# Row statistics behind the residue, four inverse steps on VectorE, the sample's inverse on GpSimd, an earlier copy of values

**Profiler page.** How to read it: one execution, slowest core, us unless ns; L and a number is a source line. 1 busy time by engine, 2 the same in 40 slices (tenths; PEclk the granted TensorE clock), 3 DMA queues, 4 the chain that set the end, 5 groups by cost and what they waited for, 6 DMA issues and landing times. The chain is left out here.

```text
span 945.8 us, 19463 instructions; the slowest of 8 cores (923.1 to 945.8 us)
## 1 busy us (share of the span) xinstructions
PE 796.9 (84%) x7102; PEld 716.5 (76%) x7102; DVE 602.3 (64%) x1326; ACT 467.5 (49%) x1301; POOL 396.2 (42%) x1044
## 2 busy tenths in 40 slices
PE   0564985998999999998888898767987799999994
PEld 0554884887888888887777887657764699999994
DVE  5765675666877776875577755935456376655555
ACT  3463764463666466556555634025431455553331
POOL 0631047577777867788778874134000000000000
PEclk9986998897999899999899999866988699999997
DMA  5615444463343344334635454563010865555531
GB/s 167 193 35 119 115 100 87 91 125 91 94 101 89 82 115 121 102 94 94 156 85 152 137 158 101 161 204 95 1 34 6 266 192 188 182 185 177 181 105 45
DMA packets 129832, 114.19 MB, mean 121 GB/s; under 512 B 69293, under 2 KB 111957, under 8 KB 129738
## 3 DMA queue, kind: packets, MB, share of 16 engines
q1 hardware_dynamic: 110154, 110.60, 41.8%
q10 hardware_dynamic: 19584, 2.36, 1.7%
HBM read 93.28 MB, written 21.48 MB: 121 GB/s over the span
## 5 line engine op out<-in xcount | busy, mean ns | idle before, releaser
L1675 POOL TENSOR_TENSOR a_lane_t<-a_lane_a,a_lane_n 128x60 f32<-128x60 f32 (+24 forms) x511 | 169.6, 332 | 118.4 <-DMA a_lane_a<-scratch_at_lanes 79.3
L175 PE MATMUL a_product<-a_h_hi,a_w_hi 128*128 128x384 f32 (+4 forms) x544 | 198.5, 365 | 5.5 <-ACT a_row L1432 3.9
L1677 POOL TENSOR_TENSOR a_lane_n<-a_lane_n,a_lane_t 128x60 f32<-128x60 f32 (+24 forms) x511 | 178.7, 350 | 40.0
L176 PE MATMUL a_product<-a_h_lo,a_w_hi 128*128 128x384 f32 (+4 forms) x544 | 181.1, 333 | 0.0
L177 PE MATMUL a_product<-a_h_hi,a_w_lo 128*128 128x384 f32 (+4 forms) x544 | 180.8, 332 | 0.0
L175 PEld LDWEIGHTS a_product<-a_h_hi,a_w_hi 128*128 128x128 f32 x544 | 109.7, 202 | 16.1 <-ACT a_row L1432 4.5
L2589 DVE TENSOR_TENSOR c_w_lo<-c_raw,c_w_hi 128x1024 fp32r<-128x1024 f32 x64 | 78.4, 1226 | 65.0 <-ACT c_w_hi L2534 65.0
L176 PEld LDWEIGHTS a_product<-a_h_lo,a_w_hi 128*128 128x128 f32 x544 | 110.2, 203 | 0.0
L177 PEld LDWEIGHTS a_product<-a_h_hi,a_w_lo 128*128 128x128 f32 x544 | 109.8, 202 | 0.1
L1065 DVE SCALAR_TENSOR_TENSOR a_row<-a_pre,a_taps,a_row 128x384 f32<-128x384 f32 (+2 forms) x156 | 94.2, 606 | 10.0 <-ACT a_row L1432 5.7
L2534 ACT ACTIVATE c_w_hi<-c_raw 128x1024 fp32r<-128x1024 f32 x64 | 67.5, 1055 | 45.7 <-PE c_product L177 39.4
(11 more groups left out here) (282 smaller groups left out, 1714.4 us busy)
## 6 DMA issues: line engine op xcount, KB each, us to landing
c_raw<-in_w_ff SPq DMA_DIRECT2D x64, 512.0 KB, 4.5
a_lane_a<-scratch_at_lanes SPq DMA_DIRECT2D x72, 128.0 KB, 3.2
a_x<-in_x SPq DMA_DIRECT2D x16, 512.0 KB, 4.6
a_own_landed<-in_w_own SPq DMA_DIRECT2D x10, 512.0 KB, 5.4
a_raw<-in_w_kv SPq DMA_DIRECT2D x9, 512.0 KB, 6.1
k_kc<-scratch_proj SPq DMA_DIRECT2D x18, 256.0 KB, 4.2
a_vc<-scratch_proj SPq DMA_DIRECT2D x18, 256.0 KB, 4.2
scratch_proj<-a_row SPq DMA_DIRECT2D x8, 576.0 KB, 3.5
```

The source lines that it names most:

```text
L175: pe.matmul(out, w_hi, x_hi, start=first, stop=False)
L176: pe.matmul(out, w_hi, x_lo, start=False, stop=False)
L1675: pool.tensor_tensor(term, left, right, ALU.mult).then_inc(s["lane_steps"], 1)
L1677: pool.tensor_tensor(here, here, term, ALU.add).then_inc(s["lane_steps"], 1)
```

**Starting point.**

| | us |
|---|---|
| median of 3 runs (948.14 to 951.71) | 948.43 |
| the profiled execution | 948.59 |
| its span, slowest core (core 1); others 923.1 to 941.1 | 945.8 |
| PE, PEld busy | 796.9, 716.5 |
| DVE, ACT, POOL busy | 602.3, 467.5, 396.2 |
| GpSimd's inverse steps, 2 x 511 instructions, busy | 169.6 + 178.7 |

**Task.**

```python
A = jnp.where(strict, beta[..., :, None] * kk * decay, 0.0)
T = A + jnp.eye(chunk, dtype=A.dtype)
W = lax.linalg.triangular_solve(T, (beta * jnp.exp(G))[..., None] * k, left_side=True, lower=True, unit_diagonal=True)
U = lax.linalg.triangular_solve(T, beta[..., None] * v, left_side=True, lower=True, unit_diagonal=True)
...
def step(S, xs):
    W_c, U_c, qk_c, qd_c, kd_c, gt_c = xs
    u = U_c - jnp.einsum('bhck,bhkv->bhcv', W_c, S)
    o = jnp.einsum('bhck,bhkv->bhcv', qd_c, S) + jnp.einsum('bhij,bhjv->bhiv', qk_c, u)
    S = gt_c[..., None, None] * S + jnp.einsum('bhck,bhcv->bhkv', kd_c, u)
    return S, o
```

**Modification.** In the first stage VectorE computes the row statistics of tile p+4 after the residue and before the take-over, and their shift at the end of the period; ScalarE's root follows in the same period and the normalisation in the next. The left keys come after the residue. The first four steps of each inverse, which touch a single column group, become one instruction each on VectorE, placed behind the update; GpSimd waits for them and does steps 4 to 30. The sample tile's inverse goes the same way (four steps on VectorE one period earlier, the others on GpSimd in the last period). In the second stage ScalarE splits seven rows of the output weights, squares queries and copies values, and then computes all probabilities of tile 0. Tile 0 keeps all its steps on GpSimd.

```diff
@@ lane_steps
+        if t == 0:
+            return 2 * (j - EMPTY)
+        return 2 * (SMALL - 1 - EMPTY + (SMALL - 1 - SHARES) * (t - 1) + j - SHARES)
+    def lane_started(t, j=SHARES):
+        return SHARES * (t - 1) + j
@@ VectorE
+        def first_inverse_steps(t):
+            dve.wait_ge(s[f"lanes_in{t % 2}"], by(t // 2, LANES_IN))
+            for j in range(SHARES):
+                here = lane_n[:, t % 2, 0, j + 1:SMALL]
+                if lane_started(t, j):
+                    dve.wait_ge(s["lane_started"], lane_started(t, j))
+                dve.scalar_tensor_tensor(here, lane_a[:, t % 2, j, j + 1:SMALL], lane_n[:, t % 2, 0, j:j + 1], here,
+                                         ALU.mult, ALU.add).then_inc(s["lane_started"], 1)
@@ VectorE, period
             slot(p - 1, 2)
-            if q is not None:
-                statistics(q)
-            if q is not None:
-                norm_shift(q)
             if f is not None:
                 strengths(f)
                 decayed_keys(f)
-                left_keys(f)
             if t is not None:
                 residue(t)
+            if f is not None:
+                left_keys(f)
             if p and norm_tile(p - 1) is not None:
                 norm_gain(norm_tile(p - 1))
                 norm_rows(norm_tile(p - 1))
+            if q is not None:
+                statistics(q)
             if t is not None:
                 take_over(t)
...
             if t is not None:
                 update(t)
+            if f:
+                first_inverse_steps(f)
+            if t is not None:
+                scale_state(t)
...
             if t is not None:
                 new_state(t)
+            if q is not None:
+                norm_shift(q)
@@ VectorE, own_period (last period)
-            if last:
-                last_inverses(0, 9)
             copy_pair_rows(t)
-            if last:
-                last_inverses(9, 14)
...
             update(t)
+            if f is not None:
+                first_inverse_steps(f)
+            scale_state(t)
@@ ScalarE, period
-            if q is not None:
-                rstd(q)
+            if p and norm_tile(p - 1) is not None:
+                normalise(norm_tile(p - 1))
             if p - 1 in ROWS:
                 silus(p - 1)
...
-            if q is not None:
-                normalise(q)
...
             slot(p, 1)
+            if q is not None:
+                rstd(q)
@@ GpSimd
-            for j in range(0 if t else EMPTY, SMALL - 1):
+            if t:
+                pool.wait_ge(s["lane_started"], lane_started(t))
+            for j in range(SHARES if t else EMPTY, SMALL - 1):
...
+        inverses(SAMPLE)
@@ ScalarE, second stage
-        for i in range(0, 5):
+        for i in range(0, 7):
             split_wo(i)
         act.wait_ge(s["consts_set"], 4)
-        probabilities(0, range(0, 4))
         square_queries(0)
         copy_values(0)
-        split_wo(5)
-        probabilities(0, range(4, HEADS))
+        probabilities(0, range(HEADS))
         query_norms(0)
-        split_wo(6)
```

More of the change, by code:

```diff
@@ L72 @@
 WO_ORDER = (4, 5, 6, 7, 0, 1, 2, 3)
-SAMPLE, LAST_STEPS = TILES - 1, 2 * (SMALL - 1)
+SAMPLE = TILES - 1
 X_AT, KC_AT, MASKS_AT, AT_AT = 131072, 151232, 159936, 164544
@@ L264, in keys_stage @@
     rel = u[0:HEADS, :, :].rearrange("p h c -> p (h c)")[:, 0:REL]
-    last_term = pre[:, 0, 0:80]
     banks = [m.ps(f"product{p}") for p in range(2)]
@@ L276, in keys_stage @@
     gate_in_done kc_in0 kc_in1 kc_in2 vc_in gate_full gates_copied cum_full cum_copied gb_full decay_done end_copied gate_exps k_turned k_summed k_logged
-    k_norms beta_done kd_done kk_full at_done v_turned v_done at_out lanes_in0 lanes_in1 lane_steps nn_out
+    k_norms beta_done kd_done kk_full at_done v_turned v_done at_out lanes_in0 lanes_in1 lane_steps lane_started nn_out
     nn_in even_turned r_full r_copied x_full x_done ks_full rn_first rn_done y_head_full y_head_copied low_full
     low_done y_full u_done s_scaled snew_full state_done masks_copied rel_full rel_copied rel_out skew_out
-    bias_in sample_in last_steps last_ks last_rn_first last_rn last_nn_out last_nn_in last_y last_u last_scaled last_snew
+    bias_in sample_in last_ks last_rn_first last_rn last_nn_out last_nn_in last_y last_u last_scaled last_snew
     last_state""".split()
@@ L431, in lane_steps @@
     def lane_steps(t, j=SMALL - 1):
-        return 2 * ((SMALL - 1) * t + j - EMPTY)
+        if t == 0:
[3 more added lines that the diff above has]
+        return SHARES * (t - 1) + j
     def lane_step(t, j):
@@ L500, in store_last_inverses @@
         def store_last_inverses():
-            sp.wait_ge(s["last_steps"], LAST_STEPS)
+            sp.wait_ge(s["lane_steps"], lane_steps(SAMPLE))
             columns = io["nn_lanes"][1].rearrange("(c q) l r -> q l c r", q=SHARES)
@@ L1177, in update, with scale_state @@
             dve.tensor_tensor(new_u(t)[:, :, :], heads4(one1, HD), across(neg_beta[:, t % 3, :], HD), ALU.mult).then_inc(s["u_done"], 1)
+        def scale_state(t):
             dve.tensor_tensor(state_after(t)[:, :, :], state_before(t)[:, :, :], across(e_end[:, t % 3, :], HD), ALU.mult).then_inc(s["s_scaled"], 1)
@@ L1295, in own_period @@
                 left_keys(f)
-            if last:
-                last_inverses(14, 19)
             residue(t)
@@ L1302, in own_period @@
             if last:
-                last_inverses(19, 25)
+                last_residue()
             take_over(t)
@@ L1308, in own_period @@
                 copy_gates(ahead)
-            if last:
-                last_inverses(25, SMALL - 1)
             update(t)
+            if f is not None:
+                first_inverse_steps(f)
+            scale_state(t)
             if ahead is not None:
                 copy_sums(ahead)
-            if last:
-                last_residue()
             new_state(t)
```

**Outcome.** The edit saved 3.4% of the run time.

The changed kernel took 917.9 us (median of 6 runs, 916.0 to 937.49); the kernel before, run beside it, 951.44 us (median of 6). The ratio is 0.9662, 95% interval 0.9622 to 0.9702: 3.4% faster, about 32 us. The forecast was 924 us. One of the six, 937.49 us, was an execution in which the cores of one die ran at a lower clock; the ratio leaves such runs out.

The account below looks back on a forecast made before the run. TensorE was taken to run most of the time, held each period by a wait that VectorE sets, with GpSimd's inverse a second limit. 948.4 - 16 - 6 - 2 = 924 us, range 908 to 941.

Parts of the forecast that it names:

- 16 us in the steady periods: First stage: TensorE's waits for VectorE's residue mostly vanish, 28 us at most, 16 credited because GpSimd's inverse also limits.
- 6 in the last one: Last period of the first stage: sample's 54 steps move to GpSimd, its solution comes about 6 us sooner.
- 2 in the second stage: Second stage: values copied ahead of the exponentials cut TensorE's 7.1 us wait; 2 us credited, as VectorE's bias work follows.
- the 2.7 us: First stage, per tile: eight GpSimd inverse instructions become four on VectorE, saving GpSimd 2.7 us for 0.9 us of VectorE.
- The way to a slower kernel: First stage: late lanes stall VectorE about 1 us in 17 periods; with late sample inverse 957 us; chance of slower 0.06.

**Why the prediction was right, and where it was wrong.**

The forecast was 924 us and the kernel took 917.9. The direction and roughly the size were right, but its terms were not: 16 us in the steady periods, 6 in the last one, 2 in the second stage, none in the ramp, in which the pipeline fills up to the update of tile 0. Measured, as medians over the cores, were 7.1, 8.5, -1.8 and 14.4 us. That the sum came near was luck.

**Main cause, first half: the ramp.** The row statistics of tile p+4 stood in VectorE's in-order stream ahead of the gain and shift of tile p+3, and in the first periods their rows had not landed. In one such period VectorE waited 5.40 us for them and TensorE 10.33 us for rows whose inputs were ready; with the statistics behind, TensorE waited 2.66 us. The late statistics alone took 17.5 us off the kernel and brought the ramp from 168.2 to 151.6 us; with them taken out of the full change the ramp was 169.6 us and the kernel 15.8 us slower. Confined to the first five periods they still gave about 11 us. Of the ramp's 14.4 us, 5.5 are matmuls that took less time, at a granted clock of 0.93 instead of 0.88, and the rest is less waiting. The forecast missed this step: it took its waits from 150 to 480 us and never looked at how the pipeline fills.

**Main cause, second half: GpSimd's inverse.** The first four of 31 steps as four instructions on VectorE shortened GpSimd's work on a tile from 27.5 to 24.8 us. With them back on GpSimd and all else changed, the 14 steady periods took 381.8 instead of 373.0 us and the kernel was 11 to 13 us slower. The stretch by itself is loose by several us (378.7 us in another kernel with the changed first stage), but the time in it without a matmul was 27.1 to 28.4 us in every kernel with 31 steps on GpSimd and 22.8 to 23.8 us in every one with 27. The forecast had the 2.7 us right and then discounted them, as GpSimd would start later behind VectorE's update. It does: it waited 39.2 us for VectorE from 150 to 480 us. But a tile's inverse was stored sooner all the same, since with all 31 steps GpSimd went nearly straight from one tile to the next (before the change it idled 14.7 of 340 us for its lanes on core 7) and set the length of a period, 27.3 us; with 27 steps a period is 26.6 to 27.1 us.

**The step that failed: the residue.** The forecast booked 16 us to the steady periods because TensorE's 19.1 us of waits for the residue, the right-hand side of a tile's solve that VectorE computes, would vanish. Those waits were fewer than booked: the 19.1 us are of the slowest core and hold one wait of 7.1 us in the ramp, while in the steady periods the median over the cores was 10.8 us. They did nearly vanish, to 1.7 us, and they were worth almost nothing. With the statistics alone put late they fell to 2.8 us and the steady periods only from 380.1 to 378.0 us. With late statistics, an early residue and the inverse whole on GpSimd the steady periods stayed at 381.8 us against 380.1 before, and VectorE's wait for inverses from DRAM, 22.1 us before on the same core and stretch, rose to 34.0 us. A wait was exchanged for the next one in the ring. With the shorter inverse the steady periods fell by 7.1 us and not 16, and they did so (to 372.1 us) even with the statistics ahead of the residue. Whether the order of residue and left keys has a share in this was not tried.

**The last period was right in mechanism and a little small.** Taking the sample tile's inverse off VectorE was put at 6 us; the stretch fell by 8.5 us with the full change and by 7.0 us with this part alone (62 instructions left VectorE and 54 came to GpSimd; the forecast had 54 for both). In the timed runs this part alone gave 3.4 us by the ratio, with an interval that holds zero, so its share of the final time stays loose.

**The second stage's 2 us failed.** The values came in time (TensorE's wait of 6.9 us for them on core 7 fell to 0.69 us), and TensorE then waited 4.4 us for the probabilities. They began 2.2 us later because VectorE's last small softmax step ahead of them took 2.38 instead of 0.15 us, on all eight cores, beside GpSimd's part of the weight splits that the new order had moved there. Taking this part out of the change altered nothing that the runs show: ratio 0.9658 without it and 0.9662 with it.

**The way to a slower kernel** did not come about. It was feared that VectorE would stall about 1 us in each of 17 periods ahead of its four steps, for lanes that had not landed, and that the residue's gain would be lost, for 957 us in all. The 957 do not follow from this: 17 us on 948.4 are 965. VectorE did stall there, but for 6.0 us in 330 us, in six periods of about twelve, and never above 1.5 us.

The result was inside the range because an overrated term, 9 us too large, and an omitted one of 14 us partly cancelled.

**What to carry to other kernels.**

Read a software pipeline in its parts, the filling as well as the steady state: an instruction that waits for a load costs most in an in-order stream when finished work for another engine stands behind it, and that happens first while the pipeline fills. Before crediting a wait that will vanish, look for the ring that sets the period (here keys, lanes, GpSimd, DRAM, the next tile two periods on) and ask which wait takes its place. Moving short instructions off the engine that runs without a gap paid here even though it then starts later. Read a wait on more than one core before it is priced, and check that its window holds one stage only. When work of GpSimd is moved, look at what VectorE does at that time.

**What the runs showed of the hardware.**

A VectorE instruction can be held for the length of a GpSimd one. In the kernel before, core 1, one step of the sample's inverse on VectorE took 4.40 us while GpSimd added the mask to the bias (VectorE's timeline, then GpSimd's):

```profile
605.88 0.21 DVE L1204 TENSOR_TENSOR a_lane_n<-a_lane_n,a_pre 128x48 f32<-128x48 f32 x1
606.12 4.40 DVE L1202 TENSOR_TENSOR a_pre<-a_lane_a,a_lane_n 128x49 f32<-128x49 f32 x1
610.56 0.21 DVE L1204 TENSOR_TENSOR a_lane_n<-a_lane_n,a_pre 128x49 f32<-128x49 f32 x1
```
```profile
605.93 4.52 POOL L1685 TENSOR_TENSOR k_bias<-k_bias,k_window 128x2048 f32<-128x2048 f32 x1 [24.43 <-DMA k_window<-in_window]
```

Its neighbours of the same size took 0.21 us, and it ended with the GpSimd instruction. The Trainium skill, page "SBUF — State Buffer", section "Who interferes with whom", has this: a VectorE instruction with two SBUF inputs contends with a GpSimd instruction that reads SBUF, and its section "SBUF: two separate sides" adds that whichever starts first holds the shared ports for its whole instruction. The trace agrees: GpSimd started 0.19 us ahead, and VectorE took 4.40 us for 0.21. How long it lasts depends on where the two meet: before the change the longest such step was 2.58 us on core 5, 2.25 us on core 7, and 0.24 us on cores 0 and 3. With the sample's inverse on GpSimd the bias sum follows it in the same queue (581.70 us for 4.49 us, core 7), and VectorE, which is done at 581.95 us, starts nothing until 589.33 us. In the changed kernel a softmax step on 8 columns, both of whose inputs lie in SBUF, took 2.38 to 2.40 us on all eight cores while GpSimd worked on output weights; it took 0.15 us on seven of eight cores in the kernel before.

A wait can be followed by slower matmuls. In the kernel before, core 1, TensorE's granted clock was 1.00 from 70.0 to 76.9 us, 0.63 over the wait of 10.33 us, and 0.50 from 87.3 to 95.0 us: the lower of its two levels, 1.2 of 2.4 GHz. Four turning matmuls took 1.11 us there. In the changed kernel they took 0.66 us, at 1.00, behind a wait of 2.66 us.

One VectorE instruction with a scalar column in place of two GpSimd ones was the cheap part: four of them took 1.10 us in a row, 0.25 us on average by themselves. The eight GpSimd instructions that they replace account for 2.7 us of a tile (27.5 against 24.8 us).
